# Eight norm tiles at the first seam: one slot, four buffers, two engines for the low parts

**Profile.** One profiled execution on the slowest core, in us unless ns is written; L12 is line 12 of the kernel. 1 busy time (PEld: TensorE's weight loads), 2 busy tenths in 40 slices (PEclk: granted clock), 3 DMA queues, 4 the chain that ended last, 5 costly groups with the idle time before them and its releaser, 6 DMA issues.

```text
span 2480.0 us, 39891 instructions
## 1 busy us (share of the span) xinstructions
PE 2403.6 (97%) x15842; PEld 2185.4 (88%) x15842; DVE 1344.9 (54%) x2176; ACT 925.6 (37%) x1412; POOL 1296.8 (52%) x836
## 2 busy tenths in 40 slices
PE   8999988899999999999999999999999999999998
PEld 6999966688789888999999988888888988999998
DVE  6799668765721422443434414534435136788885
ACT  6323246654532422212222424223324235344334
POOL 5456431534355645443434557544446458666665
PEclk9999989899999999999999999999999999999999
DMA  6219775353244553444454332555553222332232
GB/s 182 90 57 333 252 206 124 101 158 107 74 155 153 176 164 102 153 135 134 123 146 128 85 94 79 169 166 153 156 158 103 78 85 92 96 103 87 85 86 73
DMA packets 413927, 322.48 MB, mean 130 GB/s; under 512 B 86753, under 2 KB 370337, under 8 KB 412593
## 3 DMA queue, kind: packets, MB, share of 16 engines
q1 hardware_dynamic: 406656, 292.07, 40.7%
q0 software_dynamic: 5936, 26.69, 2.7%
q10 hardware_dynamic: 1152, 1.18, 0.1%
HBM read 258.78 MB, written 61.10 MB: 129 GB/s over the span
## 4 chain that ended last, share of the span: by engine, by line
PE 86%; DVE 6%; POOL 3%; ACT 2%; issue 2%; DMA 1%; SPq 0%; POOLq 0%; DVEq 0%; ACTq 0%
PE ps L270 23%; PE ps L272 22%; PE ps L271 22%; PE ps L1355 3%; PE ps L1357 3%; PE ps L1356 3%; DVE sa L726 1%; PE ps L768 1%; PE ps L784 1%; PE ps L2059 1%; POOL msum L1685 1%; PE ps L2053 1%; POOL wlo L264 1%; PE ps L2034 1%; PE ps L755 1%
## 5 line engine op out<-in xcount | busy, mean ns | idle before, releaser
L264 POOL TENSOR_TENSOR wlo<-raw,whi 128x1024 fp32r<-128x1024 f32 x276 | 672.7, 2441 | 596.3 <-ACT whi L260 594.8
L260 ACT ACTIVATE whi<-raw 128x1024 fp32r<-128x1024 f32 x276 | 289.1, 1053 | 374.4 <-PE ps L272 289.7
L1702 DVE TENSOR_TENSOR fb<-ps,ab 128x512 f32<-128x512 f32 (+2 forms) x120 | 67.1, 559 | 622.3 <-PE ps L272 557.2
L270 PE MATMUL ps<-hB,whi 128*128 128x256 f32 (+1 forms) x1216 | 364.0, 299 | 3.8 <-POOL lB L2225 3.2
L272 PE MATMUL ps<-hB,wlo 128*128 128x256 f32 (+1 forms) x1216 | 360.8, 297 | 0.0
L271 PE MATMUL ps<-lB,whi 128*128 128x256 f32 (+1 forms) x1216 | 360.8, 297 | 0.0
L270 PE MATMUL ps<-hA,whi 128*128 128x512 f32 x896 | 357.0, 398 | 2.7 <-POOL lA L1666 0.9
L271 PE MATMUL ps<-lA,whi 128*128 128x512 f32 x896 | 350.3, 391 | 0.0
L272 PE MATMUL ps<-hA,wlo 128*128 128x512 f32 x896 | 350.1, 391 | 0.0
L270 PE MATMUL ps<-rh,whi 128*128 128x512 f32 (+2 forms) x952 | 320.0, 336 | 10.4 <-DVE xA L1713 4.4
L271 PE MATMUL ps<-rl,whi 128*128 128x512 f32 (+2 forms) x952 | 314.6, 331 | 0.0
(11 more groups left out here) (379 smaller groups left out, 5027.6 us busy)
## 6 DMA issues: line engine op xcount, KB each, us to landing
raw<-in_ffn_w_gate SPq DMA_DIRECT2D x80, 512.0 KB, 4.0
raw<-in_ffn_w_up SPq DMA_DIRECT2D x78, 512.0 KB, 3.9
raw<-in_ffn_w_down SPq DMA_DIRECT2D x78, 512.0 KB, 3.4
raw<-in_ssm_w_glu SPq DMA_DIRECT2D x32, 512.0 KB, 4.1
raw<-in_ab_w_in SPq DMA_DIRECT2D x20, 512.0 KB, 4.2
raw<-in_ab_w_out SPq DMA_DIRECT2D x16, 512.0 KB, 4.0
bt<-dBT SPq DMA_DIRECT2D x16, 512.0 KB, 3.9
tm<-dT SPq DMA_DIRECT2D x16, 512.0 KB, 4.3
```

The source lines that it names most:

```text
L260: act.activation(whi[:, slot(t), :], raw[:, t % 2, :], ACT.Copy).then_inc(sem("w_hi"), 1)
L264: pool.tensor_tensor(wlo[:, slot(t), :], raw[:, t % 2, :], whi[:, slot(t), :].bitcast(F32), ALU.subtract).then_inc(sem("w_lo"), 1)
L270: pe.matmul(out, wh, rh, start=first, stop=False)
L1702: dve.tensor_tensor(fb2[:, h % 2, 0:n], out, ab2[:, h % 2, 0:n], ALU.mult).then_inc(sem("use_v"), 1)
```

**Starting point.**

| what | before |
|---|---|
| median of three runs | 2481.63 us |
| profiled execution, its own time | 2482.17 us |
| its span | 2480.0 us |
| PE busy | 2403.6 us (97%) |
| DVE busy | 1344.9 us (54%) |
| POOL busy | 1296.8 us (52%) |
| ACT busy | 925.6 us (37%) |
| chain that ended last | PE 86%, DVE 6%, POOL 3%, ACT 2% |

**Task.**

```python
def rmsnorm(x, g):
    xf = x.astype(jnp.float32)
    y = xf * lax.rsqrt(jnp.mean(xf * xf, axis=-1, keepdims=True) + RMS_EPS)
    return (y * g.astype(jnp.float32)).astype(x.dtype)

def swiglu(h, w_gate, w_up, w_down):
    return (jax.nn.silu(h @ w_gate) * (h @ w_up)) @ w_down

# layer 0
mp, kp, vp = ab_mixer_prompt(hp, ...)      # attention and gating, then one output projection
xp = xp + mp
xp = xp + swiglu(rmsnorm(xp, norm_ffn[0]), ffn_w_gate[0], ffn_w_up[0], ffn_w_down[0])
```

**Change tried.** All eight tiles of the first norm (`q == 0`) move into the second of the two slots, under a new key, `ne`. DVE does them ahead of that slot's scans; ACT and POOL do their parts of them after that slot's attention step (POOL has none). The tiles go through four buffers, the two of `nf` and the two of `nsq`. The low parts of tiles 1, 3, 5 and 7 are made by DVE, each right after its tile, in the same instruction stream; POOL makes the other four. The waits for low parts count the two engines separately. The attention steps stay in the slots they were in, and there are as many slots as before.

```diff
-        norm_soon(1, 0, 1, 4)
         new_slot(at=some_steps())
-        new_slot(at=some_steps())
+        new_slot(at=some_steps(), ne=tiles_of(1, 0, KD)[0])
...
-                for q, f in S["n0"] + S["nt"]:
+                for q, f in S["ne"] + S["n0"] + S["nt"]:
                     k, half, c = NORMS[q]
                     if q in SPLIT_NO:
...
-                        act.activation(hh[half][:, cols_of(half, f, s, n)], nf[:, u_ % 2, 0:n], ACT.Copy).then_inc(sem("m_hi"), 1)
+                        act.activation(hh[half][:, cols_of(half, f, s, n)], norm_at(q, f), ACT.Copy).then_inc(sem("m_hi"), 1)
...
-        def norm_lo(pool, q, f):
+        def norm_at(q, f):
+
+            n = HCH[NORMS[q][1]][NORMS[q][2]][1]
+            if q == 0:
+                return (nf, nsq)[f % 4 // 2][:, f % 2, 0:n]
+            return nf[:, f % 2, 0:n]
+
+        def lo_on_dve(q, f):
+            return q == 0 and f % 2 == 1
+
+        SEAM_LOWS = KD // 2
+        LO_TILES = [(q, f) for q in sorted(SPLIT_NO) for f in range(KD)]
+
+        def lo_made(eng, q, f):
+
+            upto = LO_TILES[:LO_TILES.index((q, f)) + 1]
+            on_dve = sum(lo_on_dve(*t) for t in upto)
+            if len(upto) > on_dve:
+                eng.wait_ge(sem("m_lo"), len(upto) - on_dve)
+            if on_dve:
+                eng.wait_ge(sem("x_lov"), on_dve)
+
+        def norm_lo(eng, q, f):
...
-                pool.wait_ge(sem("m_hi"), u_ + 1)
-                pool.tensor_tensor(hl[half][:, o], nf[:, u_ % 2, 0:n], hh[half][:, o].bitcast(F32), ALU.subtract).then_inc(sem("m_lo"), 1)
+                eng.wait_ge(sem("m_hi"), u_ + 1)
+                eng.tensor_tensor(hl[half][:, o], norm_at(q, f), hh[half][:, o].bitcast(F32), ALU.subtract
+                                  ).then_inc(sem("x_lov" if lo_on_dve(q, f) else "m_lo"), 1)
...
-                for q, f in S["n0"]:
-                    norm_lo(pool, q, f)
+                for q, f in S["ne"] + S["n0"]:
+                    if not lo_on_dve(q, f):
+                        norm_lo(pool, q, f)
...
-                u_ = KD * SPLIT_NO[q] + f
-                if u_ >= 2:
-                    dve.wait_ge(sem("m_lo"), u_ - 1)
-                out = nf[:, u_ % 2, 0:n]
+                at, back = LO_TILES.index((q, f)), 4 if q == 0 else 2
+                if at >= back:
+                    lo_made(dve, *LO_TILES[at - back])
+                out = norm_at(q, f)
...
                 cut2 = len(gs) // 2 if at and len(gs) >= 4 else 0
+                for n, (q, f) in enumerate(S["ne"]):
+                    norm_mid(dve, q, f)
+                    if f % 2:
+                        norm_lo(dve, q, f)
                 for i in at:
                     at_dve(dve, i, 0)
```

More of the change, by code:

```diff
@@ L854, in group @@
             return len(G) - 1
-        WORK = ("wino", "xu", "xs", "xl", "tk", "at", "mi", "ms", "zf", "sq", "n0", "nt", "pl", "pre", "prx", "pst", "hs", "sl", "st", "sx", "sc", "sd", "sy", "sv", "so", "sz", "sg", "yg", "ys", "os", "ot", "oo", "fin", "fst")
+        WORK = ("wino", "xu", "xs", "xl", "tk", "ne", "at", "mi", "ms", "zf", "sq", "n0", "nt", "pl", "pre", "prx", "pst", "hs", "sl", "st", "sx", "sc", "sd", "sy", "sv", "so", "sz", "sg", "yg", "ys", "os", "ot", "oo", "fin", "fst")
         def new_slot(groups=(), **kw):
@@ L1266, in low_made @@
             if on_dve:
-                eng.wait_ge(sem("x_lov"), on_dve)
+                eng.wait_ge(sem("x_lov"), SEAM_LOWS + on_dve)
         def weight_sums(dve, w, which):
@@ L1310, in half_dve @@
             else:
-                dve.wait_ge(sem("m_lo"), KD * len(SPLIT_NO))
+                lo_made(dve, *LO_TILES[-1])
                 dve.wait_ge(sem("m_add"), q_adds[NORMS.index((4, 0, 0))])
@@ L1862, in dense_pe @@
                         q = NORMS.index((3 if v["layer"] else 1, half, v["c"]))
-                        pe.wait_ge(sem("m_lo"), KD * SPLIT_NO[q] + j + 1)
+                        lo_made(pe, q, j)
                     r = cols_of(half, k, s, n)
```

**Effect.** The edit hardly moved the run time (+0.39%).

| what | after | before, in the same comparison |
|---|---|---|
| median (lowest to highest) | 2492.48 us (2489.21 to 2494.16, 7 runs) | 2481.63 us (2480.12 to 2483.84, 7 runs) |
| ratio, 95% interval | 1.0039 (1.0030 to 1.0049) | |
| profiled execution: own time, span | 2492.48 us, 2490.5 us | 2482.17 us, 2480.0 us |

What follows compares the result with a forecast made beforehand. DVE's end of the second slot's scans and product bounds the seam: 459.4 plus 9.3 us of pairs, then scans and product, about 9 us late, less under 1 regained, some 8.4 in all; 2490.0 us, range 2486.0 to 2493.0.

Steps and rivals of the forecast that it cites:

- The start of the chain: Second slot before the gate group: ACT's attention step ends near 457.2, two high parts near 458.5, DVE's low part near 459.4.
- A pair of tiles: On DVE ahead of the scans: two tiles 1.4, high part 0.65, low part up to 1.0; some 3.1 us, three times.
- The scans and the product: DVE, after the tiles: scans 3.4 us and product 1.3 to 2.0, ending near 473.5 to 474, about 9 us late.
- The gate group's wait for its last low part: PE in the first gate group: this wait, under 1 us, is won back because the tiles are then all there.
- Nothing behind the seam: PE behind the seam is busy almost without a gap, so nothing absorbs the delay of some 8.4 us.
- The rival: Cheaper pair chain, PE recovers most shift in later gate and attention slots: 2479 us; over 0.2% faster 0.05, within 0.2% 0.12.

**Why the prediction was right, and where it was off.**

The main cause of the 10.85 us is the order of work on DVE in one slot. PE's attention step stands ahead of its first gate group, and its transposes need the product that DVE makes after two scans. With eight norm tiles and four low parts ahead of them, the product was done at 474.6 us, and PE, busy 0.36 us of the 12 from 463 to 475, started the transposes 8.8 us later, counted from the start of the seam. With the scans and the product moved ahead of the reciprocal and all eight tiles, and nothing else changed, the kernel took 2482.73 us beside 2482.46 of the kernel before.

Point by point, with times of the changed kernel less the 1.14 us by which its seam began later:

- The start of the chain was said to be ACT's attention step, then two high parts, then DVE's first low part done near 459.4. It was done at 460.1: ACT's first high part began 0.4 us later than reckoned, and the low part took 1.35 us, not 0.9. With ACT's high parts ahead of its attention step the kernel took 6.3 us more than before and not 10.85, which shows that this wait lay on the path.
- A pair of tiles was said to take 3.1 us; it took 3.22, since a low part on DVE beside one on POOL took 1.20 and not 1.0. DVE came to its scans at 469.7 and not at 468.7.
- The scans and the product were put at 4.7 to 5.4 us, by the durations of before. They took 3.8 us, while POOL had no low part left to do. So the product ended at 473.5, where the prediction had it (473.5 to 474), and that is luck in part: a start 1.0 us too early and a stretch 0.9 to 1.6 us too long cancel.
- The gate group's wait for its last low part was said to come back, under 1 us. PE's idle time there, 0.53 us, is gone, but the group went through in 6.43 us where it took 6.74, so only 0.3 came back. Its first four matmuls took 1.87 us where they took 1.38: from 477.17 to 479.04 the granted clock was 0.50 (1.2 GHz, the lower of two levels), after PE had done nothing for 14 us. Before, the group began at the same level, but the clock was back at the higher one from the fourth matmul on (468.36).
- Nothing behind the seam was said to absorb the delay. PE is busy 109.34 us of the 110 that follow, in both kernels, and in the variants the loss in the time and the loss in the seam go together: 0.3 and -0.3 us with the scans first, 7.3 and 6.5 with all low parts made by POOL, 6.3 and 5.7 with ACT's high parts ahead of its attention step.

The seam in the traces accounts for 8.5 us, the prediction said 8.4, and the medians differ by 10.85. The 8.5 us lie inside the interval of the comparison (7.4 to 12.2 us), and between traces the time up to the seam scatters by 2.9 us and the time behind it by 1.5; no row shows another loss, so whether the 2.3 us between are more than scatter stays open.

The rival, that PE would recover most of the shift because later slots are freed of tiles (2479 us), did not hold. DVE indeed caught up at once (its next product ended at 476.6 us, PE asked for it at 484.5), but PE had no idle time left to shorten.

**What to carry to other kernels.**

When work is moved ahead in an engine's stream, ask first what stands behind it there and who waits for that; here the tiles were not what PE waited for first. Price the whole stretch in front of the result that the limiting engine needs next, waits for third engines included: here the waits for ACT (5.5 us in all) and the low parts that followed them (4.9) stood ahead of scans and a product of 3.8. And put first what the limiting engine needs first: the same eight tiles, after the scans instead of ahead of them, cost no time that the runs could show, though the tiles were ready later, because the gate group takes them one after the other.

**What the runs showed of the hardware.**

DVE and POOL slow each other more than I had reckoned. In the kernel with all low parts made by POOL, two norm tiles beside them took 3.41 us instead of 1.41, two scans 4.42 instead of 2.45, and POOL's two low parts 3.39, where a single one took 1.27. In the changed kernel DVE's own low part took 1.20 to 1.35, where a DVE product of the same 512 elements took 0.69 with POOL idle. The Trainium skill, "SBUF — State Buffer", section "SBUF: two separate sides", says that a VectorE operation with two SBUF inputs and a GpSimd operation that reads SBUF share one pair of ports by an exclusive lock, and that the second to come is blocked for the whole instruction. The trace agrees in the main for the changed kernel's low part: POOL's ran from 462.64 to 463.91, DVE's began at 463.26 and ended 0.55 us after POOL's. It agrees less where both engines ran without a pause: a tile and a low part together took 1.70 us (half of 3.41), and one after the other, by 0.70 and 1.27, they would have taken 1.97. So some 0.27 us of such a pair did overlap by the recorded times.
